# Differential attention with one softmax map per 64 partitions, a gate in plain fp32, and three early loads into the rotary buffers

## What was changed

A head's two maps now have their own score banks, each a product over 64 of the 128 contraction rows, against all 1024 keys; the query is negated and scaled, so the maximum becomes a minimum. The two probability maps are joined on VectorE, and the result is transposed. Banks 2 and 3 hold the second map of every head. The factor 1/sum of the first map goes into the gate and the head norm. The gate weights of group B are not split: x is put together again (`x_whole`) and multiplied in plain fp32. Three pieces of x land in the rotary buffers, which are unused at that time. The order of the steps around the heads is new.

```diff
+WHOLE = ("gb",)
...
-    plan += [("scores", 0), ("max", 0), ("rope", ("qa", 0)), ("exp", 0), ("own", "ga", 2, 4), ("norm", 0),
-             ("gate", "ga"), ("scores", 1), ("max", 1), ("sum", ("qa", 0)), ("window", 0),
-             ("weights", 0)]
-    splits(("gb", 0))
-    plan += [("exp", 1), ("weighed", 0), ("parted", 0), ("norm", 1), ("window", 1)]
-    splits(("gb", 1), ("gb", 2), ("gb", 3))
-    plan += [("weights", 1), ("weighed", 1)]
+    plan += [("scores", 0), ("max", 0), ("own", "ga", 1, 4), ("rope", ("qa", 0)), ("exp", 0), ("norm", 0), ("gate", "ga"),
+             ("scores", 1), ("weights", 0), ("max", 1), ("window", 0), ("exp", 1),
+             ("weighed", 0), ("parted", 0), ("norm", 1), ("sum", ("qa", 0))]
+    splits(("gb", 0), ("gb", 1))
+    plan += [("window", 1), ("scores", 2), ("weights", 1), ("wzero",), ("rope", ("ka", 0)), ("rope", ("ka", 1)), ("max", 2), ("exp", 2),
+             ("weighed", 1), ("parted", 1), ("sum", ("ka", 0)), ("sum", ("ka", 1)), ("norm", 2), ("own", "gb", 0, 2),
+             ("turn", ("ka", 0)), ("turn", ("ka", 1)), ("turned", ("ka", 0)), ("turned", ("ka", 1))]
+    splits(("gb", 2), ("gb", 3))
+    plan += [("scores", 3), ("weights", 2), ("max", 3), ("exp", 3), ("turn", ("qa", 0)), ("weighed", 2), ("parted", 2),
+             ("turned", ("qa", 0)), ("norm", 3), ("own", "gb", 2, 4)]
     splits(("h", 0))
-    plan += [("scores", 2), ("wzero",), ("rope", ("ka", 0)), ("rope", ("ka", 1)), ("parted", 1), ("max", 2), ("exp", 2), ("scores", 3),
-             ("max", 3), ("norm", 2), ("turn", ("qa", 0)), ("own", "gb", 0, 3), ("turned", ("qa", 0)), ("sum", ("ka", 0)),
-             ("sum", ("ka", 1)), ("exp", 3), ("norm", 3)]
-    splits(("h", 1))
-    plan += [("weights", 2), ("turn", ("ka", 0)), ("turn", ("ka", 1)), ("weights", 3), ("weighed", 2), ("turned", ("ka", 0)),
-             ("turned", ("ka", 1)), ("parted", 2), ("own", "gb", 3, 4), ("weighed", 3), ("parted", 3), ("gate", "gb"), ("wscores",),
-             ("wsoftmax",)]
-    splits(("vb", 0), ("h", 2))
+    plan += [("weights", 3), ("gate", "gb"), ("weighed", 3), ("parted", 3), ("wscores",), ("wsoftmax",)]
+    splits(("h", 1), ("vb", 0), ("h", 2))
...
+IN_ROPE = [("x", 5), ("x", 6), ("x", 7)]
...
-PARTED_BY_DVE = (2, 3)
+PARTED_BY_DVE = (0, 1, 2, 3)
...
-RINGED = ("qb", "qa", "ga", "kva", "gb", "h", "vb", "wo")
+RINGED = ("qb", "qa", "ga", "kva", "h", "vb", "wo")
...
-FIRST_SLOTS, ALL_SLOTS = 6, 7
+FIRST_SLOTS, ALL_SLOTS = 5, 7
...
+            if piece in IN_ROPE:
+                return (rope_raw, rope_cos, rope_sin)[IN_ROPE.index(piece)][:].rearrange("p r c -> p (r c)")
+            return raw_early[:, NO_WAIT.index(piece), :] if n < BEHIND else raw[:, raw_slot(n), :]
...
-        def score_banks(h):
-            return ps[:, 3 * (h % 2):3 * (h % 2) + 2, :].rearrange("p b c -> p (b c)"), ps[:, 3 * (h % 2) + 2, :]
+        def score_banks(h, m):
+
+            first = 2 if m == 1 else 4 * (h % 2)
+            return ps[:, first:first + 2, :].rearrange("p b c -> p (b c)")
...
+                    if kind in WHOLE:
+                        w = WHOLE_NO[(kind, p)]
+                        pe.wait_ge(whole_ok, 1)
+                        pe.wait_ge(whole_in[w % WHOLE_SLOTS], 16 * (w // WHOLE_SLOTS + 1))
+                        for k in (2 * p, 2 * p + 1):
+                            mm = pe.matmul(ps[:, OWN_BANK[kind], :], x_whole[:, k, :],
+                                           raw_whole[:, w % WHOLE_SLOTS, (k % 2) * HALF:(k % 2 + 1) * HALF],
+                                           start=(k == 0), stop=(k == KD - 1))
+                        mm.then_inc(proj_ok if p == 3 else ring_used, 1)
+                        continue
...
+                    if h >= 1:
+
+                        pe.wait_ge(exp_ok, 2 * h)
                     if h >= 2:
 
                         pe.wait_ge(at_raw_ok, 2 * (h - 1))
-                    sb, sa = score_banks(h)
-                    for level, dst in ((B, sb), (A, sa)):
-                        for c in range(0, KEYS_OF[level], HALF):
-                            for n, (a, b) in enumerate(TERMS):
-                                mm = pe.matmul(dst[:, c:c + HALF], qbd[:, a, h, level, :], kT[:, b, h, c:c + HALF],
+                    for c in range(0, S, HALF):
+                        for n, (a, b) in enumerate(TERMS):
+                            for m in range(2):
+                                rows = slice(m * HD, (m + 1) * HD)
+                                mm = pe.matmul(score_banks(h, m)[:, c:c + HALF], q_b[rows, a, h, :], kT[rows, b, h, c:c + HALF],
                                                start=(n == 0), stop=(n == 2))
-                    mm.then_inc(scores_ok, 1)
+                                if c + HALF == S and n == 2:
+                                    mm.then_inc(scores_ok, 1)
                 if st[0] == "weights":
                     h = st[1]
-                    pe.wait_ge(comb_ok, h + 1)
-                    sb, sa = score_banks(h)
-                    for level, dst, first in ((B, sb, 0), (A, sa, S)):
-                        for t in range(KEYS_OF[level] // P):
-                            mm = pe.matmul(dst[:, t * HD:(t + 1) * HD], prob[:, h % 2, first + t * P:first + (t + 1) * P],
-                                           comb[:, h % 2, level, :], start=True, stop=True)
-                    mm.then_inc(weights_ok, 1)
+                    pe.wait_ge(joined_ok, h + 1)
+                    for t in range(NS):
+                        keys_t = slice(t * P, (t + 1) * P)
+                        tr = pe.transpose(score_banks(h, 0)[:, keys_t], prob[:, h % 2, 0, keys_t], ident[:])
+                    tr.then_inc(weights_ok, 1)
...
-                    act.wait_ge(max_ok, h + 1)
                     if h >= 2:
                         act.wait_ge(weights_ok, h - 1)
-                    sb, sa = score_banks(h)
-                    for level, src, first, bias in ((B, sb, 0, 2), (A, sa, S, 3)):
-                        ins = nc.scalar.activation(prob[:, b, first:first + KEYS_OF[level]], src, ACT.Exp, scale=SCALE,
-                                                   bias=mx[:, b, bias:bias + 1], accum_out=rsum[:, b, level:level + 1])
-                    ins.then_inc(exp_ok, 1)
+                    for m in range(2):
+                        act.wait_ge(max_ok, 2 * h + m + 1)
+                        nc.scalar.activation(prob[:, b, m, :], score_banks(h, m), ACT.Exp, scale=-1.0, bias=low[:, b, m:m + 1],
+                                             accum_out=rsum[:, b, m:m + 1]).then_inc(exp_ok, 1)
...
+                if st[0] == "whole":
+
+                    dve.wait_ge(hi_ok, hi_count(("x", KD - 1)))
+                    dve.wait_ge(lo_dve, dve_pieces.index(("x", KD - 1)) + 1)
+                    dve.wait_ge(proj_ok, proj_count(("kb", NS - 1)))
+                    nc.vector.tensor_tensor(x_whole[:], *(x_pairs[:, NS // 2 - 1, part, :, CHUNK:CHUNK + P].bitcast(F32)
+                                                          for part in range(2)), ALU.add).then_inc(whole_ok, 1)
...
-                    by_chunk = [v.rearrange("p (c s) -> p c s", s=CHUNK) for v in (sa, sb[:, HALF:S])]
-                    hidden = [mask[:, level].unsqueeze(2).broadcast_to([P, HALF // CHUNK, CHUNK]) for level in range(2)]
-                    nc.vector.tensor_tensor_reduce(out=by_chunk[A], in0=by_chunk[A], in1=hidden[A], scale=1.0, scalar=NEG, op0=ALU.add,
-                                                   op1=ALU.max, accum_out=mx[:, b, 1:2])
-                    link(nc.vector.tensor_reduce(mx[:, b, 0:1], sb[:, 0:HALF], AX_X, ALU.max))
-                    link(nc.vector.tensor_tensor_reduce(out=by_chunk[B], in0=by_chunk[B], in1=hidden[B], scale=1.0,
-                                                        scalar=mx[:, b, 0:1], op0=ALU.add, op1=ALU.max,
-                                                        accum_out=mx[:, b, 0:1]))
-                    nc.vector.tensor_scalar(mx[:, b, 2:4], mx[:, b, 0:2], -SCALE, None, ALU.mult).then_inc(max_ok, 1)
+                        dve.wait_ge(exp_ok, 2 * (h - 1))
+                    for m in range(2):
+                        dve.wait_ge(scores_ok, 2 * h + m + 1)
+                        by_chunk = score_banks(h, m).rearrange("p (c s) -> p c s", s=CHUNK)
+
+                        nc.vector.tensor_tensor_reduce(out=by_chunk, in0=by_chunk, in1=hidden, scale=1.0, scalar=FAR, op0=ALU.add,
+                                                       op1=ALU.min, accum_out=low[:, b, m:m + 1]).then_inc(max_ok, 1)
                 if st[0] == "norm":
                     h = st[1]
                     b = h % 2
-                    dve.wait_ge(exp_ok, h + 1)
-                    link(nc.vector.reciprocal(rinv[:, b, :], rsum[:, b, :]))
+                    dve.wait_ge(exp_ok, 2 * h + 2)
                     if h == 0:
                         dve.wait_ge(lam_ok, 1)
```

(103 more changed lines are left out.)

99 lines of the change are left out of this document (45 added, 54 removed).

## What the kernel has to compute

```python
q_b = apply_rope(q_b.reshape(B, S, DIFF_HEADS, 2, HEAD_DIM), cos, sin)      # 4 heads, 2 maps of 64
k_b = apply_rope(k_b.reshape(B, S, DIFF_HEADS, 2, HEAD_DIM), cos, sin)
s = jnp.einsum('bqhtd,bkhtd->bhtqk', qi, k).astype(jnp.float32) * scale
p = jax.nn.softmax(jnp.where(allowed, s, NEG_INF), axis=-1)                 # chunks of 64 frames, causal
a = p[:, :, 0] - lam * p[:, :, 1]
out = jnp.einsum('bhqk,bkhe->bqhe', a, v)
out_b = rmsnorm(out, subln_w, SUBLN_EPS) * (1.0 - lambda_init) * jax.nn.silu(g_b)
x = x + jnp.einsum('bse,ed->bsd', jnp.concatenate([out_a, out_b], axis=-1), w_o[l])
return rmsnorm(x, final_norm_w, NORM_EPS)
```

## Baseline

| | before |
|---|---|
| time, median of 3 runs (lowest to highest) | 188.16 us (181.58 to 195.1) |
| the profiled execution's own time / its span | 182.92 us / 181.1 us |
| spans of the 8 cores | 175.2 to 181.1 us |
| TensorE busy, share of the span | 163.6 us, 90% |
| VectorE | 133.8 us, 74% |
| ScalarE | 106.3 us, 59% |
| GpSimd | 27.7 us, 15% |
| HBM read | 32.11 MB, 180 GB/s over the span |
| chain of work that ended last | TensorE 32%, VectorE 30%, DMA 18%, ScalarE 6%, issue 6% |

### Profiler output for the unedited kernel

How to read it: one execution, slowest core, us unless ns; L and a number is a source line. 1 busy time by engine, 2 the same in 40 slices (tenths; PEclk the granted TensorE clock), 3 DMA queues, 4 the chain that set the end, 5 groups by cost and what they waited for, 6 DMA issues and landing times.

```text
span 181.1 us, 2497 instructions; the slowest of 8 cores (175.2 to 181.1 us)
## 1 busy us (share of the span) xinstructions
PE 163.6 (90%) x894; PEld 140.5 (78%) x894; DVE 133.8 (74%) x229; ACT 106.3 (59%) x193; POOL 27.7 (15%) x41
## 2 busy tenths in 40 slices
PE   6869999999798969999969999999999999969960
PEld 6647888888575848889968869889888988868850
DVE  0527758582999899898997899897969259966261
ACT  4338774937995265927593076679576156754131
POOL 1000010441351200001240260042300000004011
PEclk9978999999999999999985999999999999999997
DMA  4999999896789545786037500305563903980003
GB/s 111 170 286 362 340 328 308 235 307 222 250 261 294 182 103 218 232 219 248 3 113 270 197 0 3 115 0 162 195 228 120 335 12 86 291 314 7 0 0 116
DMA packets 10811, 32.79 MB, mean 181 GB/s; under 512 B 1712, under 2 KB 2480, under 8 KB 10800
## 3 DMA queue, kind: packets, MB, share of 16 engines
q1 hardware_dynamic: 10512, 32.44, 56.1%
q10 hardware_dynamic: 288, 0.20, 0.3%
HBM read 32.11 MB, written 0.52 MB: 180 GB/s over the span
## 4 chain that ended last, share of the span: by engine, by line
PE 32%; DVE 30%; DMA 18%; ACT 6%; issue 6%; SPq 5%; POOL 1%; POOLq 0%; DVEq 0%; ACTq 0%
PE ps L754 12%; DMA raw<-in_pieces 10%; DMA raw_early<-in_pieces 8%; DVE ring_a L1036 6%; PE ps L601 5%; PE ps L814 4%; PE ps L710 3%; DVE x_pairs L1033 3%; SPq L569 3%; PE ps L719 3%; PE ps L771 2%; SPq L556 2%; DVE rope_cos L1054 2%; DVE rope_sin L1059 2%; DVE comb L1128 2%
## 5 line engine op out<-in xcount | busy, mean ns | idle before, releaser
L608 PE MATMUL ps<-wkb,x_pairs 128*128 128x512 f32 x192 | 47.5, 404 | 2.3 <-DVE x_pairs L1021 2.3
L608 PEld LDWEIGHTS ps<-wkb,x_pairs 128*128 128x128 f32 x192 | 36.5, 194 | 10.6 <-DVE x_pairs L1021 3.1
L1036 DVE TENSOR_TENSOR ring_a<-raw,ring_a 128x1024 fp32r<-128x1024 f32 x28 | 33.9, 1234 | 4.8 <-ACT ring_a L831 4.6
L754 PE MATMUL ps<-at,ring_a 128*128 128x512 f32 (+1 forms) x168 | 30.6, 339 | 0.1
L754 PEld LDWEIGHTS ps<-at,ring_a 128*128 128x128 f32 x168 | 26.3, 189 | 3.8 <-issue 0.3
L831 ACT ACTIVATE ring_a<-raw 128x1024 fp32r<-128x1024 f32 x28 | 28.6, 1056 | 0.9 <-DMA raw<-in_pieces 0.8
L601 PE MATMUL ps<-ring_a,x_pairs 128*128 128x512 f32 x90 | 22.0, 395 | 0.0
L601 PEld LDWEIGHTS ps<-ring_a,x_pairs 128*128 128x128 f32 x90 | 16.5, 188 | 3.3
L719 PE MATMUL ps<-comb,prob 128*128 128x64 f32 x96 | 13.2, 302 | 1.9 <-DVE comb L1128 1.9
L719 PEld LDWEIGHTS ps<-comb,prob 128*128 128x128 f32 x96 | 12.8, 216 | 2.6 <-DVE comb L1128 2.5
L925 ACT ACTIVATE prob<-ps,mx 128x1024 f32<-128x1024 f32 (+1 forms) x8 | 7.1, 898 | 12.2 <-DVE mx L1116 12.1
(11 more groups left out here) (147 smaller groups left out, 258.3 us busy)
## 6 DMA issues: line engine op xcount, KB each, us to landing
raw<-in_pieces SPq DMA_DIRECT2D x46, 512.0 KB, 4.8
raw_early<-in_pieces SPq DMA_DIRECT2D x8, 512.0 KB, 11.9
raw<-in_pieces SPq DMA_DIRECT2D x7, 256.0 KB, 9.7
x_mine<-in_x_own SPq DMA_DIRECT2D x1, 512.0 KB, 7.2
fin_w<-in_final_w SPq DMA_DIRECT2D x1, 512.0 KB, 8.0
out<-yw SPq DMA_DIRECT2D x1, 320.0 KB, 2.5
sin<-in_sin SPq DMA_DIRECT2D x1, 288.0 KB, 16.3
raw<-in_pieces SPq DMA_DIRECT2D x2, 128.0 KB, 3.4
```

What stands on the lines that cost most here:

```text
L608: mm = pe.matmul(ps[:, KEY_BANK[t], :], x_pairs[:, t % 4, a, k, t // 4 * P:(t // 4 + 1) * P], wkb[:, b, k, :], start=(k == 0 and n == 0), ...
L754: mm = pe.matmul(dst, hi_lo[a][:, t * P:(t + 1) * P], weights, start=(t == 0 and n == 0), stop=(t == NS - 1 and n == 2))
L1036: ins = nc.vector.tensor_tensor(lo, src, hi.bitcast(F32), ALU.subtract)
```

## Timing with the edit

Slower: a run takes 1.2% more time than it did.

The changed kernel took 1.0124 times as long as the kernel before (95% interval 1.0068 to 1.0179): about 2.2 us slower, where 5 us less had been forecast. The profiled execution took 185.28 us, its span was 183.3 us, and its cores took 176.0 to 183.3 us. TensorE is busy 158.2 us (163.6 before), VectorE 133.5 (133.8).

What follows compares the result with a forecast made beforehand. It counted both TensorE and VectorE, nearly full, as the bound. TensorE's 5 to 11 us less, cut by an about even VectorE and the order of heads, became 5 us off about 182 us: 177 us, range 171 to 184.

Steps and rivals of the forecast that it cites:

- TensorE, 5 to 11 us less: TensorE, 75 to 125 us: transposes for weighting products minus 8, half-row scores plus 1.6 or minus 4, plain fp32 gate plus 1.
- VectorE about even: VectorE: minus 4.9 us of split remainders and 3.3 of comb, against x copy 1.2, joining 5.6, two heads' remainders about 2.
- I expect 5 us off the stage: Head stage: TensorE's 5 to 11 us saving, cut by VectorE and the order of the heads, leaves 5 us.
- Scores that wait for the exponentials of the head before: Head stage, way to slower: serial half-row products, scores waiting some 3 us per head, clock falling; about 187 us; over 2% slower 0.15.
- The lower clock: Granted clock, mean 0.68 between 90 and 100 us before; its falling was part of the way to slower, without its own size.
- The three early loads, nothing to 1 us, and the value stage unchanged: Three extra early loads counted as costing nothing to 1 us; the value stage was taken as unchanged.

## Afterwards

### Why the prediction was wrong

The prediction had the kernel 5 us faster; it is 2.2 us slower (ratio 1.0124, interval 1.0068 to 1.0179). Main cause: in the head stage, from the first maximum (now minimum) of a head to the first gather, VectorE works its steps in order and sets the length. It is busy 33.1 us there, 33.2 before, and its waits (the stage less the busy time) rose from 2.9 to 5.0 us. The waits for ScalarE's rounded weights alone rose from 0.4 to 3.1 us: 1.8 us came with the remainders of heads 0 and 1, which moved onto VectorE from GpSimd, and 0.9 with head 2, whose remainders the new order puts right behind their rounding.

With the order alone changed, so that another step of VectorE runs during the rounding, the stage fell from 38.1 to 35.6 us and the kernel was close to level with the one before (1.004 of it); with the two heads' remainders back on GpSimd it was 36.0 us and 1.001.

- **TensorE, 5 to 11 us less: right, and beside the point.** The transposes took 5.5 us for 13.2, the scores 7.9 for 10.3, the plain fp32 gate 7.2 where 7 was estimated, 8.8 us less in all (7.7 + 2.4, less 1.3 for a gate that took 5.9). On the slowest core TensorE is busy 28.3 us of the stage in place of 35.7; on all cores it idles 8.7 to 10.3.
- **VectorE about even: right.** The four remainders of the gate's weights, a fifth that moved behind the stage, and the comb went; 5.1 us of joining and two heads' remainders came.
- **The failed step is the next one: "I expect 5 us off the stage".** The saving on TensorE was to be "cut by VectorE", but no sum leads from 5 to 11 us on one engine and about nothing on the other to these 5. Taken off the 36.1 us before, they leave 31.1, less than the 33.1 for which VectorE is busy: with VectorE's work even, the most that could go was its 2.9 us of waiting.
- **What was not in the sum: VectorE's waits.** Moving two heads' remainders was priced at their busy time, about 2 us. The 0.9 us of rounding ahead of each was left out; before, GpSimd did that waiting.
- **Scores that wait for the exponentials of the head before**, with half-row products one after another and TensorE's clock falling, 187 us: the way to slower that was named, and not the one that came. The half-row products ran side by side (1.66 us for the 12 of a head), and VectorE waited for scores 0 to 1.4 us a core. With the gate's four splits back on VectorE the stage took 41.6 us on cores at a mean clock of 0.88 and of 0.71 alike.
- **The lower clock** is a smaller loss. On the slowest core TensorE is idle 4.4 us ahead of the last head's transposes, which then took 1.97 us where those of heads 1 and 2 took 1.09; the first gather took 5.8 to 6.9 us on three of eight cores, 4.4 before. That is 0.7 us in the mean of the first gather, enough for the 0.4 us by which the part behind the stage grew.
- **The three early loads, nothing to 1 us, and the value stage unchanged: not contradicted.** The stage begins at 77.6 us for 77.8, with the whole copy of x (1.2 us) now ahead of it, and from the first gather to the end it is 63.9 us for 63.5. What the loads gave by themselves was not measured.

Still open is what the joining pass costs by itself: with 896 of its 1024 columns left out VectorE's work fell by 3.3 us, but the only trace of that was taken at a clock of 0.8, where VectorE then waited for TensorE. So no run shows that less work on VectorE alone, with its waits as they are, makes the stage shorter at the higher clock; four splits more, 4.3 us of work, made it 3.5 us longer.

### What to carry to other kernels

When two engines are both nearly full in a stage, expect no more than the smaller of their savings; here VectorE's was zero, and the 8.8 us of TensorE's gave nothing. Work moved onto an engine that takes its steps in order costs its duration and the wait for its input, unless another ready step stands between the two; that step, the next head's joining, was there, and moving it ahead took 2.5 us off the stage without taking any work away. Count waits per step in the list of the engine that sets the stage, with the order as written.

### What the runs showed of the hardware

Products over rows 0 to 63 and 64 to 127, issued in turn into separate banks, run side by side: the two of a pair start 3 to 4 ns apart and take 0.39 us each, and the 12 products of 64x512 of a head took 1.66 us at full clock, 0.14 us each, where one of 128x512 takes about 0.25 (42 in 10.4 us before). The Trainium skill, "TensorE: Matmul & The Clock Gate", section "Why this matters for your kernels", says that products with a small contraction run concurrently when they lie in distinct row groups, and gives it for slices of 32 rows; with slices of 64 the trace agrees.

VectorE's steps take longer beside GpSimd's. On the slowest core after, at the end of the head stage, in order of time (start, duration in us):

```profile
115.37 1.28 POOL L1312 TENSOR_TENSOR gate_b<-gate_b,sub_w 128x512 f32<-128x512 f32 x1
...
116.09 1.11 DVE L565 TENSOR_TENSOR at_near<-at_raw,at_near 128x512 fp32r<-128x512 f32 x1 [0.36 <-ACT at_near L870]
116.73 1.37 POOL L1315 TENSOR_TENSOR gate_b<-gate_b,rinv 128x512 f32<-128x512 f32 x1
117.12 1.26 DVE L565 TENSOR_TENSOR at_far<-at_raw,at_far 128x256 fp32r<-128x256 f32 x1
```

The two remainders take 1.11 and 1.26 us beside GpSimd's gate products, and 0.69 and 0.42 for the other heads: 1.26 us more (1.11 + 1.26 - 0.69 - 0.42), right ahead of the first gather. They end 0.55 and 0.28 us after GpSimd's step has ended. The Trainium skill, "SBUF — State Buffer", section "Who interferes with whom", says that a VectorE instruction with two inputs in SBUF contends with a GpSimd instruction that reads SBUF, that the ports they share are an exclusive lock, and that the order of issue decides which one blocks; the trace agrees. So moving such steps from VectorE to GpSimd gives back less than their time: with the remainders of heads 0 and 1 back on GpSimd VectorE was busy 32.6 us in the stage for 33.1, 0.5 us for 2.2 us moved. The kernel before shows a like loss: one pair of comb fillings took 2.06 us beside GpSimd's remainders, the other pairs 0.42.
